# Sparse attention: the values of the older pair ahead of the transposes in TensorE's order

**Trace summary.** How to read it: one execution, slowest core, us unless ns; L and a number is a source line. 1 busy time by engine, 2 the same in 40 slices (tenths; PEclk the granted TensorE clock), 3 DMA queues, 4 the chain that set the end, 5 groups by cost and what they waited for, 6 DMA issues and landing times.

```text
span 2658.6 us, 38009 instructions
## 1 busy us (share of the span) xinstructions
PE 2578.4 (97%) x13182; PEld 2122.5 (80%) x13182; DVE 1592.6 (60%) x2456; ACT 1048.7 (39%) x1662; POOL 256.4 (10%) x187
## 2 busy tenths in 40 slices
PE   8999999999999999999989999999999999999997
PEld 6887788888787878888878776788888888888886
DVE  6763665656568866555664786555555655644445
ACT  5334522223347853222353276452223423523333
POOL 2320100000211010000030100310000401300002
PEclk9999999999999999999989999999999999999999
DMA  3221344444320024444432100234444243323222
GB/s 132 72 87 64 111 142 142 142 143 149 134 72 25 25 95 142 145 142 151 139 119 72 48 1 1 80 106 142 148 142 142 88 142 119 103 98 101 95 95 79
DMA packets 79338, 277.48 MB, mean 104 GB/s; under 512 B 8448, under 2 KB 11904, under 8 KB 78720
## 3 DMA queue, kind: packets, MB, share of 16 engines
q1 hardware_dynamic: 58560, 205.55, 23.3%
q10 hardware_dynamic: 20672, 70.51, 8.0%
HBM read 273.92 MB, written 2.10 MB: 104 GB/s over the span
## 4 chain that ended last, share of the span: by engine, by line
PE 79%; DVE 5%; ACT 2%; issue 1%; DMA 1%; POOL 0%; DVEq 0%; ACTq 0%; SPq 0%
PE banks L2346 64%; PE banks L2906 2%; PE banks L2390 2%; PE banks L2744 2%; DVE w_lo L1390 1%; PE banks L2780 1%; PE banks L2848 1%; PE banks L2759 1%; DMA w_raw<-weights 1%; PE banks L2860 1%; PE banks L2877 1%; PE banks L2691 1%; ACT w_hi L676 1%; DVE norm_y L2050 0%; PE banks L2775 0%
## 5 line engine op out<-in xcount | busy, mean ns | idle before, releaser
L676 ACT ACTIVATE w_hi<-w_raw 128x1024 fp32r<-128x1024 f32 x367 | 386.4, 1053 | 631.4 <-PE banks L2346 516.7
L2346 PE MATMUL banks<-h_hi,w_hi 128*128 128x512 f32 x1600 | 628.4, 393 | 1.4 <-DVE w_lo L1390 1.0
L2346 PE MATMUL banks<-h_hi,w_lo 128*128 128x512 f32 x1600 | 623.6, 390 | 0.0
L2346 PE MATMUL banks<-h_lo,w_hi 128*128 128x512 f32 x1600 | 623.3, 390 | 0.0
L1390 DVE TENSOR_TENSOR w_lo<-w_raw,w_hi 128x1024 fp32r<-128x1024 f32 x367 | 482.2, 1314 | 104.7 <-ACT w_hi L676 88.8
L2346 PE MATMUL banks<-g_hi,w_hi 128*128 128x512 f32 (+1 forms) x1108 | 426.9, 385 | 9.6 <-DVE w_lo L1390 8.2
L2346 PE MATMUL banks<-g_hi,w_lo 128*128 128x512 f32 (+1 forms) x1108 | 422.8, 382 | 0.0
L2346 PE MATMUL banks<-g_lo,w_hi 128*128 128x512 f32 (+1 forms) x1108 | 422.8, 382 | 0.0
L2346 PEld LDWEIGHTS banks<-h_hi,w_hi 128*128 128x128 f32 x1600 | 300.8, 188 | 67.5 <-issue 2.8
L2346 PEld LDWEIGHTS banks<-h_lo,w_hi 128*128 128x128 f32 x1600 | 300.7, 188 | 63.2 <-issue 1.7
L2346 PEld LDWEIGHTS banks<-h_hi,w_lo 128*128 128x128 f32 x1600 | 300.7, 188 | 63.1
(11 more groups left out here) (399 smaller groups left out, 3337.7 us busy)
## 6 DMA issues: line engine op xcount, KB each, us to landing
w_raw<-weights SPq DMA_DIRECT2D x384, 512.0 KB, 3.2
ada_raw<-ada ACTq DMA_DIRECT2D x112, 512.0 KB, 3.3
nsa_bias<-nsa_bias ACTq DMA_DIRECT2D x6, 512.0 KB, 3.6
x<-x SPq DMA_DIRECT2D x4, 512.0 KB, 6.7
out<-x SPq DMA_DIRECT2D x8, 256.0 KB, 2.1
mix_cum<-ret_tab ACTq DMA_DIRECT2D x1, 1024.0 KB, 4.7
rows_c<-c_rows ACTq DMA_DIRECT2D x1, 1024.0 KB, 5.2
nsa_w<-cmp_w ACTq DMA_DIRECT2D x1, 1024.0 KB, 6.6
```

Source lines behind the costliest of these rows:

```text
L676: act.activation(w_hi[s][:], w_raw[s][:], ACT.Copy).then_inc(w_hi_done, 1)
L2346: mm = pe.matmul(bank, w[s][:, k, :], m[:, k, :], start=(n == 0 and a == 0), stop=(n == kts - 1 and a == 2))
```

**Old kernel.**

| | before |
|---|---|
| time, median of 3 | 2658.22 us (2656.99 to 2660.06) |
| the profiled execution | 2660.46 us, span 2658.6 us |
| PE busy | 2578.4 us, 97% |
| DVE busy | 1592.6 us, 60% |
| ACT busy | 1048.7 us, 39% |
| scores L2744, first to last start | 794.4 to 939.7 us |
| transposes L2759 | 320 matmuls, 807.4 to 947.0 us |
| values with compressed keys L2775 | 128 matmuls, 810.6 to 948.0 us |

**Task.**

```python
def block(args):                     # 128 queries; 16 heads in 2 groups, 64 wide
    ...
    o_c = jnp.einsum('bgrqc,bcgd->bqgrd', p_c, v_cmp.astype(f32))    # compressed keys
    ...
    s_s = jnp.where(dist_s >= 0, s_s - slopes * dist_s, NEG_INF)     # chosen blocks
    p_s = jax.nn.softmax(s_s.reshape(b_, G, R, Q_BLOCK, -1), axis=-1).reshape(s_s.shape)
    o_s = jnp.einsum('bgrqnl,bgqnld->bqgrd', p_s, vg.astype(f32))
    ...
    p_w = jax.nn.softmax(s_w, axis=-1)                               # window
    o_w = jnp.einsum('bgrqk,bkgd->bqgrd', p_w, vwb.astype(f32))
    o = g5[..., 0:1] * o_c + g5[..., 1:2] * o_s + g5[..., 2:3] * o_w
```

**Modification.** The loop body of TensorE's program keeps all its instructions and waits. The block that issues the transposes of job j - 3 now stands behind the block that issues the values. The programs of the other engines stay as they are.

```diff
@@ -2744,21 +2744,6 @@
                     mm.then_inc(n_s, 1)
-                if 3 <= j < NSA_JOBS + 3:
-                    i = j - 3
-                    qi = (i // 2) % TT
-                    for b in range(2):
-                        pe.wait_ge(n_p, 2 * i + b + 1)
-                        if i:
-                            pe.wait_ge(n_tk, 2 * (i - 1) + b + 1)
-                        if i == 0 and b == 0:
-                            pe.wait_ge(c_kept, 3)
-                        if i == NSA_TURN_AT and b == 1:
-                            pe.wait_ge(c_kept, 4)
-                        for t in range(qi + 1):
-                            mm = pe.transpose(psum[6 + b][:, t * P:(t + 1) * P], S3["e"][:, i % 3, b, t * P:(t + 1) * P],
-                                              ident)
-                        mm.then_inc(n_t, 1)
                 if j >= 5:
                     i, b = (j - 5) // 2 * 2, (j - 5) % 2
                     m, qi = i // 8, (i // 2) % TT
@@ -2781,6 +2766,21 @@
                             if last:
                                 mm.then_inc(n_o, 1)
+                if 3 <= j < NSA_JOBS + 3:
+                    i = j - 3
+                    qi = (i // 2) % TT
+                    for b in range(2):
+                        pe.wait_ge(n_p, 2 * i + b + 1)
+                        ...
+                        mm.then_inc(n_t, 1)
```

More of the change, by code:

```diff
@@ L2783, in _ @@
                                 mm.then_inc(n_o, 1)
+                if 3 <= j < NSA_JOBS + 3:
[3 more added lines that the diff above has]
+                        pe.wait_ge(n_p, 2 * i + b + 1)
+                        if i:
+                            pe.wait_ge(n_tk, 2 * (i - 1) + b + 1)
+                        if i == 0 and b == 0:
+                            pe.wait_ge(c_kept, 3)
+                        if i == NSA_TURN_AT and b == 1:
+                            pe.wait_ge(c_kept, 4)
+                        for t in range(qi + 1):
+                            mm = pe.transpose(psum[6 + b][:, t * P:(t + 1) * P], S3["e"][:, i % 3, b, t * P:(t + 1) * P],
+                                              ident)
+                        mm.then_inc(n_t, 1)
             pairs("out1", g_hi, g_lo, fresh=(g_ready, G_BEFORE["nsa_in"], IN_ORDER))
```

**After the run.** About level: a run takes 0.17% more time than it did.

| | before | after |
|---|---|---|
| time, median of 18 runs each | 2659.62 us (2656.80 to 2663.48) | 2664.97 us (2658.52 to 2668.18) |
| span of the profiled execution | 2658.6 us | 2661.7 us |
| PE busy | 2578.4 us | 2580.2 us |

The changed kernel is slower: the ratio is 1.0017, 95% interval 1.0010 to 1.0024, which on 2659.62 us is 4.5 us (2.7 to 6.4); the two medians differ by 5.35 us, inside that interval.

What follows compares the result with a forecast made beforehand. TensorE was taken to set the stage's pace, but a slackless loop through the other engines to decide the change: 4.1 us over about 7 cycles plus about 0.7 us, 4.8 us in all, giving 2663.0 us, range 2657 to 2670.

Steps and rivals of the forecast that it cites:

- 4.8 us inside the stage: In the one changed stage, some 145 us long: 4.1 us over the cycles and about 0.7 us for the last values.
- the loop through the copies, the exponential and VectorE's packed stretch: From the sixth step's copies to the scores at the cycle's turn: no slack, so scores start 0.58 us later.
- 0.58 us in each of about seven cycles: Sixth step of each cycle: values ahead delay the copies, and the scores with them, 4.1 us in all.
- TensorE would hardly wait at the transposes: TensorE in the changed stage: busy in every slice, so little idle time that values could fill.
- Its way to a faster kernel: VectorE recovers the delay in 5.3 us idle, values fill stage-end waits: 2656 us; faster by over 0.2%: chance 0.08.
- 0.7 us for the last values: End of the stage: the last values wait for the last copy, about 0.7 us.

**Why the prediction came true, and which of its terms was too large.**

The stage works in cycles of eight steps (four query blocks, two heads each). The main cause of the loss is the sixth step of every cycle. There 0.59 us of values now go ahead of the transposes (869.28 to 869.87 us in the trace), and a loop without slack hangs on these transposes: ScalarE's copies and exponential, VectorE's reciprocal, scaling, subtraction and reductions, and then the scores at the turn of the cycle. From the transposes to the scores of the next second step it took 7.49 us before and 7.49 us after, although the values had left that leg. With the new order in that step alone the cycle went from 17.60 to 18.33 us and the kernel was slower by a ratio of 1.0022 (1.0012 to 1.0032); with the old order put back in that step alone it fell from 17.91 to 17.52 us, and the kernel was level with the one before, 0.9995 (0.9985 to 1.0005).

**The prediction forecast slightly slower, 2663.0 us, range 2657 to 2670.** The kernel took 2664.97 us against 2659.62 us, a ratio of 1.0017 (1.0010 to 1.0024). Direction and size held, the size in part by luck: it was added up from 4.8 us inside the stage, of which the traces show 2.5 us.

**It said that the loop through the copies, the exponential and VectorE's packed stretch has no slack.** This held, and is shown from its VectorE side too: with VectorE's 0.69 us subtraction taken out of that stretch, the changed kernel's cycle fell from 17.91 to 17.33 us, but that of the kernel before only from 17.60 to 17.46 us. In the old order TensorE's own work filled that leg of 7.49 us as well, so VectorE's relief was worth little; in the new order TensorE needed at most 6.92 us there and waited for VectorE for the rest.

**It counted 0.58 us in each of about seven cycles, 4.1 us.** This term was too large. From the first scores of the second cycle to those of the last, six cycles on, the traces show 2.0 us more, and within the last cycle 0.1 us less. The delay itself was 0.65 us a cycle (scores of the sixth step to its transposes: 0.82 us before, 1.47 us after), but the new order also won something back that the sum left out: from the scores of the second step to those of the sixth TensorE took 8.95 us where it had taken 9.29 us. Of these 0.34 us some 0.22 us lie in the second step, 2.68 us long before and 2.46 us after. There the transposes had started at 873.80 us, when the first of the two scalings that began at 873.20 us (1.00 us for both) was done; the values now cover that wait. With VectorE relieved and the order unchanged that step took 2.51 us, so about 0.17 us of the 0.22 us were this wait. The other 0.12 us are spread over the three steps that follow, 0.03 to 0.06 us in each; their cause stays open. So the cycle grew by 0.65 - 0.34 = 0.31 us.

**It said that TensorE would hardly wait at the transposes, so that there was little to fill.** This is the step that failed, by 0.17 us in one of eight steps. The list of waits had shown only two such waits of TensorE's weight loads between 812 and 949 us, 1.4 us in all; this one, which comes back in every cycle, isn't in it.

**Its way to a faster kernel was that VectorE makes up the delay in its 5.3 us of idle time.** Those waits for transposes did fall to 1.9 us, but the leg from the sixth step's transposes to the scores stayed at 7.49 us, so nothing was made up where it counts.

**It gave 0.7 us for the last values, which wait for the last copy.** From the last scores to the first matmul of the next stage it took 10.91 us before and 11.52 us after, 0.61 us more.

**What it didn't see.** A transpose of compressed probabilities that is issued once, in the tenth step of the stage, waits for copies of transposes that now stand right before it: 1.10 us in the changed kernel, 0.23 us before. Most of it was made good later: over the second cycle the stage lost 0.51 us, 0.20 us more than in a later one.

**What stays open.** From the ninth job's scores to the next stage the traces show 132.67 us before and 135.17 us after. These 2.5 us (0.51 in the second cycle, 1.49 in the five that follow, 0.50 from there to the end) are slightly below the lower end of the interval of the measured loss, 2.7 to 6.4 us. The stretch ahead of it, from the first job's scores, took 23.83 us after the change and 23.86 us in a trace with the old order in which TensorE's clock fell at the same place, so the change costs nothing there. A part of the rest may go with the clock. The mean granted clock was 0.984 or lower in 12 of the 18 runs of the changed kernel, and in 9 of 31 of the kernel before, timed beside the experiments. At 0.984 the means of the two kernels are 2665.22 us (11 runs) and 2662.77 us (9 runs), 2.45 us apart; at 0.985 they are 3.6 us apart (3 and 14 runs). That the change lowers the clock isn't shown: the kernel before with VectorE's subtraction moved, in the old order, had 0.984 or lower in 6 of 10 runs.

TensorE's line was busy for 17.00 of 17.00 us before the change, and still 0.14 us of a cycle could be won in the same order of its work, by relieving VectorE. The Trainium skill says that the matmul busy share is not a good measure of how close TensorE is to its peak, because pipelined instructions look smaller in the trace (Perfetto Trace Analysis, Identifying the Most-Contended Engine). The trace agrees in so far as a full line was no sign of a limit: those 0.14 us were still there.

**What to carry to other kernels.**

Before two groups are swapped on an engine that looks full, ask which of them starts a chain through other engines, and follow that chain to where it comes back; an instruction that closes a loop without slack goes first, one that is only consumed late goes behind it. Count both legs of the loop: the swap here cost 0.65 us a cycle in one and gave back 0.34 us in another. Order can also be chosen step by step: the old order in one step of eight removed the loss.

**What was not expected of the hardware.**

The first scores of the stage started at 794.60 us in the trace before and at 796.31 us in the trace after, although the program is the same up to there. TensorE's granted clock, the third figure from the end in busy time by stretch, differs ahead of it. The kernel before:

```profile
790.00:800.00 10.00, 7.22 (x44) 6.25 (x43) 5.98 (x13) 3.79 (x8) 4.34 (x3) 1.00 0.14 52
```

The kernel before with VectorE's subtraction moved, whose order on TensorE is the old one:

```profile
790.00:800.00 10.00, 7.22 (x30) 5.86 (x29) 4.46 (x10) 3.02 (x5) 4.33 (x3) 0.84 0.16 52
```

The changed kernel was granted 0.84 there too, and so were the three other kernels that were profiled. In the changed kernel the clock was 0.50, 1.2 instead of 2.4 GHz, from 790 to 793 us, although TensorE's line had been busy throughout just before (787 to 790 us). In the kernel before it had been busy throughout there as well, and the clock stayed at 1.00; it fell later, to a mean of 0.70 from 799 to 802 us and 0.50 from 802 to 805 us. The stage of the second of these traces began at 796.14 us, with the old order, so the later start doesn't come from the change; why the clock falls earlier in some executions isn't shown. For this reason cycles at full clock were compared here, and not the spans of single traces.
